# Layer norms with other chains of dependent steps, the residual centred ahead by GpSimd, another slot rule for the weights, and another VectorE operation for the low parts

## The edit

- `unit` and `freed`: a unit's slot is its number in the whole stream modulo 4. Before, each layer began again at slot 0, though a layer has 122 units.
- GpSimd subtracts the provisional mean from the residual tiles 2 to 15 before the products are added (`ysub`); VectorE still does it for tiles 0 and 1. The copy `centred` is gone from the sums; they read the residual itself.
- The token sums of the mean are taken by TensorE apart from those of the squares. The mean's diagonal tiles are made before the variance, epsilon is added as the bias of the square root, a square root is issued ahead of the chain, the shift is taken from its bank by ScalarE instead of added by VectorE, and one matmul of 512 columns spreads a diagonal where four of 128 did.
- The low parts of weights and of `x_lo` are made by SCALAR_TENSOR_TENSOR (times 1.0, minus the high part) where TENSOR_TENSOR was used.
- At the last layer the weighted sums of the last tile are put in between the steps of the norm, part of the RMS steps runs ahead of the last sum, two of GpSimd's subtractions wait for the RMS steps, and the tiles run two ahead where four did.
- The splits of the next layer's first weights move from the norm to the last tiles of the output projection, except one. There are fewer fill matmuls. ScalarE writes x_hi before x_res. The first tiles of the second block end in another order.

```diff
...
-        slot_uses = [len(range(s, LAYER_UNITS, SLOTS)) for s in range(SLOTS)]
         def unit(l, pos, i=0):
-            return (pos % SLOTS, l * LAYER_UNITS + pos + SLOTS * i,
-                    l * slot_uses[pos % SLOTS] + pos // SLOTS + 1 + i)
+            g = l * LAYER_UNITS + pos
+            return g % SLOTS, g + SLOTS * i, g // SLOTS + 1 + i
         def freed(l, pos, i=0):
-            return l * LAYER_UNITS + pos + SLOTS * i - (1 if pos < 2 else 3)
+            return l * LAYER_UNITS + pos + SLOTS * i - 3
...
                                  for t in (RAW, WH))
-                    nc.vector.tensor_tensor(out=both, in0=raw, in1=both.bitcast(F32), op=ALU.subtract)\
-                        .then_inc(w_lo, 1)
+                    nc.vector.scalar_tensor_tensor(out=both, in0=raw, scalar=1.0, in1=both.bitcast(F32),
+                                                   op0=ALU.mult, op1=ALU.subtract).then_inc(w_lo, 1)
                     continue
-                nc.vector.tensor_tensor(out=WL[:, slot, :cols[n]], in0=RAW[:, slot, :cols[n]],
-                                        in1=WH[:, slot, :cols[n]].bitcast(F32), op=ALU.subtract).then_inc(w_lo, 1)
+                nc.vector.scalar_tensor_tensor(out=WL[:, slot, :cols[n]], in0=RAW[:, slot, :cols[n]], scalar=1.0,
+                                               in1=WH[:, slot, :cols[n]].bitcast(F32), op0=ALU.mult,
+                                               op1=ALU.subtract).then_inc(w_lo, 1)
...
                 for b in range(4):
+                    if gated and b == 1:
+                        pool.wait_ge(S["acc"], 3 * KT)
+                    if gated and b == 2:
+                        pool.wait_ge(S["r_v"], 1)
...
                 nc.gpsimd.memset(A2[:, :], 0.0).then_inc(S["zero"], 1)
+                pool.wait_ge(S["sh_b"], l + 2)
+                for k in range(2, KT):
+                    nc.gpsimd.tensor_tensor(out=Y[:, k, :], in0=Y[:, k, :], in1=SB[:, :], op=ALU.subtract)\
+                        .then_inc(S["ysub"], 1)
...
-                normalise_sub(l + 1)
+                normalise_sub(l + 1, l + 1 == DEPTH)
...
             def stat_square(n, k):
-                act.wait_ge(S["ct"], KT * n + k + 1)
+                act.wait_ge(*centred(n, k))
                 act.wait_ge(S["sum2"], KT * (n - 1) + k)
                 if n == DEPTH and not (isinstance(k, int) and k == 0):
                     act.wait_ge(S["acc"], 3 * k)
-                nc.scalar.activation(SQ[:, :], CT[:, :], ACT.Square).then_inc(S["c_sq"], 1)
+                nc.scalar.activation(SQ[:, :], feature(Y, k), ACT.Square).then_inc(S["c_sq"], 1)
...
+            def root(n):
+                act.wait_ge(S["st_v"], 3 * n)
+                nc.scalar.activation(ST[:, 24:28], ST[:, 20:24], ACT.Sqrt, bias=ST[:, 3:4]).then_inc(S["st_sd"], 1)
+                act.wait_ge(S["bc_m"], n)
+                nc.scalar.activation(SB[:, :], PS[2][:, :], ACT.Copy).then_inc(S["sh_tot"], 1)
             def norm_end(n):
                 if n:
-                    act.wait_ge(S["st_v"], 4 * n)
-                    nc.scalar.activation(ST[:, 24:28], ST[:, 20:24], ACT.Sqrt).then_inc(S["st_sd"], 1)
+                    root(n)
...
                 out_stat(KT - 1)
-                split(l, T_OUT + KT, (1,))
-                split(l, T_OUT + KT + 1)
+                split(l, T_OUT + KT + 1, (1,))
...
-                if isinstance(k, int) and k == 0:
+                if isinstance(k, int) and k < 2:
                     dve.wait_ge(S["sh_b"], n + 1)
-                dve.wait_ge(S["c_sq"], KT * n + k)
+                    TT(out=Y[:, k, :], in0=Y[:, k, :], in1=SB[:, :], op=ALU.subtract).then_inc(S["ct"], 1)
+                dve.wait_ge(*centred(n, k))
                 dve.wait_ge(S["sum1"], KT * (n - 1) + k)
-                if n == DEPTH and not (isinstance(k, int) and k == 0):
-                    dve.wait_ge(S["acc"], 3 * k)
-                TT(out=CT[:, :], in0=feature(Y, k), in1=SB[:, :], op=ALU.subtract).then_inc(S["ct"], 1)
-                dve.wait_ge(S["ct"], KT * n + k + 1)
-                TT(out=A1[:, :], in0=A1[:, :], in1=CT[:, :], op=ALU.add).then_inc(S["sum1"], 1)
+                TT(out=A1[:, :], in0=A1[:, :], in1=feature(Y, k), op=ALU.add).then_inc(S["sum1"], 1)
                 dve.wait_ge(S["c_sq"], KT * n + k + 1)
                 dve.wait_ge(S["sum2"], KT * (n - 1) + k)
                 TT(out=A2[:, :], in0=A2[:, :], in1=SQ[:, :], op=ALU.add).then_inc(S["sum2"], 1)
-                if n == DEPTH:
+                if n == DEPTH and not (isinstance(k, int) and k == KT - 1):
                     weighted(k)
-            def weighted(k):
+            def weighted(k, parts=(0, 1, 2)):
                 first = isinstance(k, int) and k == 0
-                for total, tile_of, weight in ((A4, CT, G2), (A5, CT, GB2), (A3, SQ, G2)):
+                y = feature(Y, k)
+                if not first and parts[0] == 0:
+                    dve.wait_ge(S["acc"], 3 * k)
+                for total, tile_of, weight in [((A4, y, G2), (A5, y, GB2), (A3, SQ[:, :], G2))[n] for n in parts]:
                     if first:
-                        TS(total[:, :], tile_of[:, :], column(weight, k), None, ALU.mult).then_inc(S["acc"], 1)
+                        TS(total[:, :], tile_of, column(weight, k), None, ALU.mult).then_inc(S["acc"], 1)
                     else:
-                        STT(out=total[:, :], in0=tile_of[:, :], scalar=column(weight, k), in1=total[:, :],
+                        STT(out=total[:, :], in0=tile_of, scalar=column(weight, k), in1=total[:, :],
...
-            def norm_end(n, meanwhile=None):
-                dve.wait_ge(S["st_mm"], n)
-                TS(ST[:, 16:24], PS[3][:, 0:8], 1.0 / D, None, ALU.mult).then_inc(S["st_v"], 1)
-                dve.wait_ge(S["st_v"], 4 * n - 3)
-                TT(out=ST[:, 28:32], in0=ST[:, 16:20], in1=ST[:, 16:20], op=ALU.mult).then_inc(S["st_v"], 1)
-                dve.wait_ge(S["st_v"], 4 * n - 2)
-                TT(out=ST[:, 20:24], in0=ST[:, 20:24], in1=ST[:, 28:32], op=ALU.subtract).then_inc(S["st_v"], 1)
-                dve.wait_ge(S["st_v"], 4 * n - 1)
-                TS(ST[:, 20:24], ST[:, 20:24], LN_EPS, None, ALU.add).then_inc(S["st_v"], 1)
+            def mean_diag(n):
+                dve.wait_ge(S["mean_mm"], n)
+                TS(ST[:, 16:20], PS[3][:, 0:4], 1.0 / D, None, ALU.mult).then_inc(S["st_v"], 1)
+                dve.wait_ge(S["st_v"], 3 * n - 2)
                 for t in range(QB):
                     TS(DG[0][:, t, :], IDN[:, :], ST[:, 16 + t:17 + t], None, ALU.mult).then_inc(S["dg_m"], 1)
+                TT(out=ST[:, 28:32], in0=ST[:, 16:20], in1=ST[:, 16:20], op=ALU.mult).then_inc(S["st_v"], 1)
+            def variance(n):
+                dve.wait_ge(S["st_v"], 3 * n - 1)
+                dve.wait_ge(S["st_mm"], n)
+                STT(out=ST[:, 20:24], in0=PS[6][:, 0:4], scalar=1.0 / D, in1=ST[:, 28:32], op0=ALU.mult,
+                    op1=ALU.subtract).then_inc(S["st_v"], 1)
+            def scale_diag(n):
...
-                if meanwhile:
-                    meanwhile()
-                dve.wait_ge(S["bc_m"], n)
-                TT(out=SB[:, :], in0=SB[:, :], in1=PS[2][:, :], op=ALU.add).then_inc(S["sh_tot"], 1)
-                dve.wait_ge(S["bc_r"], n)
...
                     dve.wait_ge(S["n_x"], norm_uses(n, k))
-                    TT(out=XL[:, k, :], in0=Y[:, k, :], in1=XH[:, k, :].bitcast(F32), op=ALU.subtract)\
-                        .then_inc(S["x_lo_s"], 1)
+                    STT(out=XL[:, k, :], in0=Y[:, k, :], scalar=1.0, in1=XH[:, k, :].bitcast(F32), op0=ALU.mult,
+                        op1=ALU.subtract).then_inc(S["x_lo_s"], 1)
...
+            shift, r = ST[:, 16:20], ST[:, 28:32]
+            ra, rb = RT[:, 0:4], RT[:, 4:8]
+            def rms_step(n, ins):
+                ins.then_inc(S["r_step"], 1)
+                dve.wait_ge(S["r_step"], n)
+            def rms_early():
+                dve.wait_ge(S["g_all"], 2)
+                rms_step(1, TS(ra, shift, KC[:, 0:1], None, ALU.mult))
+                dve.wait_ge(S["acc_mm"], 1)
+                rms_step(2, STT(out=ra, in0=PS[5][:, 0:4], scalar=-2.0, in1=ra, op0=ALU.mult, op1=ALU.add))
+                rms_step(3, TT(out=ra, in0=ra, in1=shift, op=ALU.mult))
+                dve.wait_ge(S["acc_mm"], 2)
+                STT(out=rb, in0=shift, scalar=KC[:, 1:2], in1=PS[1][:, 0:4], op0=ALU.mult, op1=ALU.subtract)\
+                    .then_inc(S["r_step"], 1)
             def rms_gain():
-                shift, r = ST[:, 16:20], ST[:, 28:32]
-                s4, s5, s3 = PS[5][:, 0:4], PS[5][:, 4:8], PS[5][:, 8:12]
-                a, b = RT[:, 0:4], RT[:, 4:8]
-                steps = 0
-                def step(ins):
-                    nonlocal steps
-                    steps += 1
-                    ins.then_inc(S["r_step"], 1)
-                    dve.wait_ge(S["r_step"], steps)
```

(161 more changed lines are left out.)

## The computation

```python
def layernorm(x, g, b):                       # LN_EPS = 1e-5
    mu = jnp.mean(x, axis=-1, keepdims=True)
    var = jnp.mean(jnp.square(x - mu), axis=-1, keepdims=True)
    return (x - mu) * lax.rsqrt(var + LN_EPS) * g + b

h = layernorm(x, emb_ln_g, emb_ln_b)
for l in range(2):                            # hybrid layers
    proj = h @ w_in[l]                        # 2048 -> 4928
    mix = ...                                 # attention, pooling and convolution, gated
    out = mix @ w_out[l] + b_out[l]           # 2048 -> 2048
    h = layernorm(ALPHA * h + out, ln_g[l], ln_b[l])
# second block
h2 = rms_norm(h, norm_g) * (1 + scale) + shift
z = h2 @ w_in_2                               # 2048 -> 7184
...
return rms_norm(h + gate * (y @ w_out_2), final_g)
```

## Where the time went without the edit

| | before |
|---|---|
| median of 3 runs | 2486.23 us (2485.54 to 2486.4) |
| the profiled execution's own time / its span | 2488.04 us / 2486.4 us |
| TensorE matmul busy | 2405.4 us (97%) |
| VectorE busy | 1278.9 us (51%) |
| ScalarE busy | 884.7 us (36%) |
| GpSimd busy | 395.5 us (16%) |
| mean granted TensorE clock | 0.984 |
| first layer norm behind a projection | from about 784 us |
| second one, with the RMS norm | from about 1532 us |

### Its profile

The page is one execution under the profiler, slowest core; times in us unless marked ns, Lnnn a source line. Parts: engine busy times, 40 slices in busy tenths (PEclk is TensorE's granted clock), DMA queues, the critical chain, the costliest instruction groups (busy, mean ns, idle before and its releaser), DMA issues.

```text
span 2486.4 us, 31635 instructions
## 1 busy us (share of the span) xinstructions
PE 2405.4 (97%) x11524; PEld 1979.9 (80%) x11524; DVE 1278.9 (51%) x1854; ACT 884.7 (36%) x1336; POOL 395.5 (16%) x391
## 2 busy tenths in 40 slices
PE   4999999999999999999999999999999999999997
PEld 2888888888888788888888888788878888887886
DVE  8665544367445655543367666734245444444333
ACT  4522222366223522222366222522234444444221
POOL 5400000033002400000033001303001122222000
PEclk8999999999999999999999998999999999999999
DMA  4455554211322455554211232323222222223332
GB/s 142 148 180 176 170 184 135 85 52 60 102 93 76 143 183 174 171 181 142 85 51 60 93 101 102 140 89 101 94 92 71 82 76 76 76 76 110 119 101 76
DMA packets 78281, 277.70 MB, mean 112 GB/s; under 512 B 8832, under 2 KB 9088, under 8 KB 77824
## 3 DMA queue, kind: packets, MB, share of 16 engines
q1 hardware_dynamic: 61344, 213.29, 26.1%
q0 software_dynamic: 16864, 63.45, 7.5%
HBM read 268.31 MB, written 8.39 MB: 111 GB/s over the span
## 4 chain that ended last, share of the span: by engine, by line
PE 81%; issue 10%; DVE 5%; POOL 3%; ACT 2%; DMA 0%; DVEq 0%; ACTq 0%; SPq 0%; POOLq 0%
PE bank L327 25%; PE bank L329 25%; PE bank L328 25%; POOL sum L412 1%; DVE w_lo L322 1%; PE bank L2038 1%; DVE x_lo L1096 1%; POOL probs L399 1%; PE bank L1956 1%; ACT w_hi L299 1%; PE bank L2102 0%; PE bank L1798 0%; PE bank L1799 0%; DVE x_res L1700 0%; PE bank L2103 0%
## 5 line engine op out<-in xcount | busy, mean ns | idle before, releaser
L329 PE MATMUL bank<-x_hi,w_hi 128*128 128x512 f32 x2880 | 1124.6, 391 | 0.0
L328 PE MATMUL bank<-x_hi,w_lo 128*128 128x512 f32 x2880 | 1123.4, 390 | 0.0
L327 PE MATMUL bank<-x_lo,w_hi 128*128 128x512 f32 x2368 | 945.6, 399 | 23.9 <-DVE x_lo L1096 17.3
L322 DVE TENSOR_TENSOR w_lo<-w_raw,w_hi 128x1024 fp32r<-128x1024 f32 (+1 forms) x384 | 482.5, 1259 | 766.6 <-ACT w_hi L299 764.4
L299 ACT ACTIVATE w_hi<-w_raw 128x1024 fp32r<-128x1024 f32 x390 | 407.7, 1049 | 934.4 <-PE bank L329 910.7
L329 PEld LDWEIGHTS bank<-x_hi,w_hi 128*128 128x128 f32 x2880 | 541.7, 188 | 115.1
L328 PEld LDWEIGHTS bank<-x_hi,w_lo 128*128 128x128 f32 x2880 | 542.6, 188 | 107.1 <-issue 2.2
L327 PEld LDWEIGHTS bank<-x_lo,w_hi 128*128 128x128 f32 x2368 | 447.0, 189 | 117.5 <-issue 22.9
L327 PE MATMUL bank<-mix_lo,w_hi 128*128 128x512 f32 x640 | 252.3, 394 | 1.2 <-issue 0.8
L399 POOL TENSOR_SCALAR probs<-probs,stats 128x128 f32<-128x128 f32 (+3 forms) x128 | 138.6, 1089 | 672.3 <-DVE stats L1450 672.1
L327 PEld LDWEIGHTS bank<-mix_lo,w_hi 128*128 128x128 f32 x640 | 120.7, 189 | 27.0 <-issue 1.4
(11 more groups left out here) (334 smaller groups left out, 2288.8 us busy)
## 6 DMA issues: line engine op xcount, KB each, us to landing
w_raw<-stream SPq DMA_DIRECT2D x390, 512.0 KB, 3.5
ada_w<-wada POOLq DMA_DIRECT2D x96, 512.0 KB, 4.6
x_res<-xT SPq DMA_DIRECT2D x16, 256.0 KB, 5.5
x_res_spill<-x_res POOLq DMA_DIRECT2D x8, 512.0 KB, 6.1
x_res<-x_res_spill POOLq DMA_DIRECT2D x8, 512.0 KB, 7.3
outT<-x_res SPq DMA_DIRECT2D x16, 256.0 KB, 2.3
cond_b<-cond POOLq DMA_DIRECT2D x2, 1024.0 KB, 6.3
row_params<-rows POOLq DMA_DIRECT2D x1, 1536.0 KB, 7.2
```

The costliest lines, as they stand in the source:

```text
L322: nc.vector.tensor_tensor(out=WL[:, slot, :cols[n]], in0=RAW[:, slot, :cols[n]], in1=WH[:, slot, :cols[n]].bitcast(F32), op=ALU.subtract). ...
L327: nc.tensor.matmul(out, wh, xl, start=first, stop=False)
L328: nc.tensor.matmul(out, wl, xh, start=False, stop=False)
L329: return nc.tensor.matmul(out, wh, xh, start=False, stop=last)
```

## On the chip

The edit hardly moved the run time (-0.17%).

| | before | after |
|---|---|---|
| median | 2486.95 us (20 runs) | 2482.61 us (20 runs, 2480.2 to 2485.13) |
| span of the profiled execution | 2486.4 us | 2481.6 us |

The ratio of after to before is 0.9983, with a 95% interval of 0.9977 to 0.9989: faster by 4.3 us, where 17.5 us were forecast. The measured time lies above the range.

What follows compares the result with a forecast made beforehand. TensorE was taken to bound the kernel, with gains where projections wait for norms: embedding norm 1, first norm 5, second norm 10.5, attention 1, sum 17.5 us, so 2469 us, between 2463 and 2476.

Steps and rivals of the forecast that it cites:

- stalls behind the first norm: Products after the first norm: shorter TensorE waits, as VectorE's time per feature tile falls under TensorE's 2.05 us; 1 us.
- The operation with a scalar: Making x_lo at the norms: 1.15 us subtraction beside GpSimd becomes an operation that took 0.74 us there.
- VectorE's pace: At the first norm: VectorE's time per feature tile falls from about 1.7 to 1.3 us, under TensorE's 2.05.
- the 8%: Where GpSimd is idle: the operation with a scalar takes about 8% longer; part of the 2492 us case.
- the embedding norm: At the embedding norm: the operation with a scalar gives about 1 us.
- the attention stages: In the attention stages: shorter contention with GpSimd gives perhaps 1 us.
- First norm: At the 16.2 us gap: no last-tile add, wait for squares or 1.93 us weight split; start 4 us earlier.
- Second norm: At the 30.6 us gap: first product 13 to 14 us earlier, 3 us given back, net 10.5 us.
- the loss forecast from the clock: At the second norm: products may start at half clock; shares the 3 us given back with VectorE's tight pace.
- VectorE's thin reserve: Behind the second norm: VectorE's 1.92 us per tile leaves little under 2.05 for the split at k = 2.
- The strongest way to a slower kernel: Norms and attention: slower scalar operation, half clock and starving on VectorE; attention loses some 5 us; 2492 us, slower 0.02.

## Afterwards

### Why the prediction was wrong: the work given to GpSimd was not priced on VectorE

**The main cause of the miss.** The forecast was 2469 us (2463 to 2476), 17.5 us less than before, and the kernel took 2482.61 us, 4.3 us less. The change cut the waits at the two norms by 15.1 us in the traces (from the last product of one projection to the first of the next 16.19 to 11.82 us and 30.62 to 19.91 us), and lost 8.8 us of it in the second layer, in its output projection. GpSimd subtracts the provisional mean from 14 residual tiles there in a row, 23.01 us long. Each VectorE operation beside it ends about 1.05 us later than alone, and so the split that makes the low part of a weight unit comes too late. TensorE stands still for 6.1 us and then runs at half clock (granted 0.50 in the 5 us from 1395, 0.84 in the next 5). With the subtraction back on VectorE the kernel took 2473.58 us, and with GpSimd held to one subtraction per tile 2471.11 us; in both TensorE was busy throughout that stretch. These two kernels keep the moved weight splits and the new slot rule, so neither of those is the cause by itself. The forecast added up what leaves VectorE's chains at the norms and had no term for what the moved operations do to their neighbours in the projection. This step of the sum was missing, and it is worth 9 to 11.5 us.

With GpSimd paced, the forecast of 2469 us would have been 2 us off, in part by luck: by the stages of its trace the second norm then gives 8.9 us net, where 10.5 were counted, and the products of the two layers give 2.7 us, where 2 were counted for stalls behind the first norm and for the attention.

**The operation with a scalar.** The prediction said that x_lo, the low part of a normalised tile, is not stretched beside GpSimd when it is made by an operation with a scalar, since such an operation had taken 0.74 us there, and that VectorE's pace falls from 1.7 to 1.3 us per tile. This was a misreading. In the trace of before, that operation and its neighbour on GpSimd were:

```profile
1559.70 0.74 DVE L1144 SCALAR_TENSOR_TENSOR x_lo<-h_unshifted,mod,x_hi 128x512 fp32r<-128x512 f32 x1
...
1560.19 1.39 POOL L386 TENSOR_TENSOR centred<-x_res,shift 128x512 f32<-128x512 f32 x1 [1.18 <-ACT x_res L533]
1560.37 0.68 DVE L1090 TENSOR_TENSOR squares<-squares,bank 128x512 f32<-128x512 f32 x1
```

VectorE's began first and the two overlapped by 0.25 us only, so if one of them waited it was GpSimd's (1.39 us, where 1.27 is its time alone). What then ran beside GpSimd read a bank. In the changed kernel x_lo with a scalar has a median of 1179 ns. With the low parts of the weights and of x_lo made by the plain subtraction again the median is 1178 ns, and the whole kernel took 2482.81 us. Where GpSimd is idle the two take 675 and 678 ns, so the 8% that the prediction feared for the operation with a scalar did not appear either. VectorE's pace stayed near 1.7 us, TensorE's waits behind the first norm stayed (1.9 + 0.5 us against 1.7 + 0.7), the first product after the embedding norm came 0.5 us earlier where 1 us was counted, and the attention stages gained nothing (4.3 us of waiting for GpSimd's `probs` in both traces).

The Trainium skill, SBUF — State Buffer, section "SBUF: two separate sides", says that VectorE and GpSimd share one pair of ports under an exclusive lock. It is taken by a VectorE operation that has two inputs in SBUF, against a GpSimd operation that reads SBUF, or that runs in a mode of two ports, and whoever comes second waits until the other's instruction has ended. The traces agree: in the row of 14 the delay is about 1.05 us and does not grow with the operation (0.48 to 1.51 us, 0.69 to 1.75, 1.22 to 2.25), and operations whose second input is a bank kept their 0.67 to 0.69 us. The operation of 0.48 us has a single tensor input; no run shows in which mode it ran.

**First norm.** An earlier start of 4 us was forecast from the removed add, the mean that no longer waits for the squares, and the split that left the chain. The gap shrank by 4.37 us. This step held. The 1 us for shorter stalls behind it did not come, as VectorE's pace did not change.

**Second norm.** The forecast was a first product 13 to 14 us earlier, 3 us of it given back. The gap shrank by 10.71 us. The parts can be read off: the last tile's add began 0.20 us after TensorE had gone on from the last product instead of 1.75, and the small RMS steps took 0.15 to 0.23 us each, where three of them had taken 0.87, 0.99 and 1.19 us beside GpSimd. But the token sums and the spreading ran at half clock (granted 0.50 from 1540 to 1545), VectorE waited 2.06 and 1.42 us for two of these sums, and the first x_lo was ready at 1554.6. The four diagonal tiles of the RMS scale did stretch beside GpSimd, 2.56 us where they had taken 0.87, but TensorE waited only 0.2 us for them. The clock was back to full before the products began, so the loss forecast from the clock did not occur there. The products of the last block took 2.1 us longer instead. Within them TensorE waited for x_lo three times (1.42, 0.22 and 0.94 us), and not once before the change. The forecast named VectorE's thin reserve and a weight split put behind the third tile (k = 2) as a reason. That split took 1.72 us, x_lo behind it 1.10 instead of 0.74, and the wait of 1.42 us ended with that x_lo; the other two came 13 to 15 us later. No run took the split out, so this share is argued and not shown. Net, 8.6 us were won where 10.5 were expected.

**The risk.** The strongest way to a slower kernel was sought in the operation with a scalar and in the clock behind the norms, in the right engine but in the wrong stages. The chance of 0.95 for a gain over 0.2% was too high: the measured gain was 0.17% (0.11 to 0.23). A stage without any idle time of TensorE was taken as a stage that cannot be lost, though the change put 23 us of GpSimd work into it.

**What stays open.** Of the 10.8 us between the second layer's products in the changed kernel and in the paced one, 6.1 us are the wait and about 3 us, by an estimate, the clock behind it (0.50 over the 4 us left of one window and 0.84 over the next 5). The rest was not traced, nor why the second layer's products are 2.0 us shorter in the paced kernel than before the change, nor the 1.7 us by which the paced kernel's gap at the second norm is shorter than the changed kernel's. In that gap the clock came back sooner: behind the window at 0.50 the next 5 us had 0.89 in the paced kernel and 0.66 in the changed one.

### What to carry to other kernels

Work that moves from VectorE to GpSimd is not gone for VectorE: price each moved operation as a delay for the VectorE operation beside it, here about 1.05 us each where they run in a row, and compare the sum with VectorE's idle time tile by tile, not over the kernel. If it does not fit at once, spread it: one semaphore wait that held GpSimd to one operation per tile was worth 11.5 us. Before a duration is read as "beside another engine", check that both rows overlap for most of their length and that their operands lie in the same memory.

### What the runs showed of the hardware that was not expected

- Beside a row of 14 GpSimd subtractions a VectorE operation on SBUF gains a constant, not a factor: 0.48 to 1.51 us for a TENSOR_SCALAR with one tensor input of 512 columns, 0.69 to 1.75 for a TENSOR_TENSOR, 1.22 to 2.25 for a split of 1024 columns. GpSimd's own subtraction went from 1.27 to 1.64 us (23.01 us for 14; 25.54 us, 1.82 each, in the first layer). Where the two overlap in part, less is added: x_lo took 0.94 and 1.18 us at the first norm, and 0.68 alone.
- It makes no difference whether two SBUF inputs are combined by TENSOR_TENSOR or SCALAR_TENSOR_TENSOR: 1178 and 1179 ns beside GpSimd, 678 and 675 ns alone.
- A stop of 6.1 us in a stretch that had run at full clock was followed by half clock (1.2 GHz, granted 0.50) before the clock rose again, which cost about 3 us more by an estimate from the two windows' clocks.
